# Moving three quarters of one adaLN modulation section from TensorE to VectorE in a hybrid backbone step

## What was changed

The section g2 now comes first in the order of the modulation. Its first three groups (12 steps) are summed by VectorE: for each of the four blocks of a step and each of the two conditioning vectors, one operation multiplies a 128x512 block by a column held per partition and adds it to a 128x512 sum in SBUF. A step is cut in halves of four operations; the first stands in a slot, the second behind the next quarter of the main product. Each of the first twelve slots takes one such step. After four steps TensorE folds the 128 partitions of both sums with two matmuls into a 2x512 row (`vsum`), which ScalarE copies out. The remaining 52 steps stay as they were, two to a slot, and so end in the 38th slot instead of the 32nd.

```diff
--- before.py
+++ after.py
@@ -159,6 +159,7 @@
 H_SCORE, H_ROW = 0, 2048
 H_CARRY = 640
 H_RC = 960
+H_SUM = 960
 F_A, F_B, F_SIL, F_HF = 0, 640, 960, 1280
 G_GATE, G_BIAS, G_LN = 0, 1024, 1536
 HIGH = 2560
@@ -167,7 +168,9 @@
 FIRST_STEPS = 32
 RING = 2
-ADA = [(2, "row", 0), (4, "col", SC), (3, "col", SH), (5, "row", 1)]
+ADA = [(5, "row", 1), (2, "row", 0), (4, "col", SC), (3, "col", SH)]
+V_GROUPS = 3
+V_STEPS = 4 * V_GROUPS
 X_AFTER = {0: 2, 1: 3, 2: 4}
 UNIT_AFTER = {7: 0, 8: 1, 11: 2, 31: 3}
 TURN_AFTER = {0: (0,), 1: (1,), 2: (2, 3), 3: (4,)}
@@ -232,26 +235,34 @@
 def with_modulation(flat):
-    out, done, behind = [], 0, []
+    out, done, behind, second = [], 0, [], None
     for item in flat:
         if item not in (SLOT, INNER):
             out.append(item)
+            if item[0] == "main" and second is not None:
+                out.append(("vada", done // 4, 2 * (done % 4) + 1))
+                done, second = done + 1, None
+                if done % 4 == 0:
+                    behind.append(done // 4 - 1)
             continue
-        last = None
-        if done < ADA_STEPS:
-            out += [("ada", done // 4, done % 4), ("ada", done // 4, done % 4 + 1)]
-            done += 2
-            last = done // 4 - 1 if done % 4 == 0 else None
         if item == SLOT:
             for a in behind:
-                if ADA[a // 4][1] == "col":
+                if a < V_GROUPS:
+                    out += [("vsum", a, 0), ("row_store", a, 0)]
+                elif ADA[a // 4][1] == "col":
                     out.append(("adacol", a, 0))
                 else:
                     out += [("adasum", a, 0), ("row_store", a, 0)]
             behind = []
-        if last is not None:
-            out.append(("adarow", last, 0))
-            behind.append(last)
+        if done < V_STEPS:
+            second = done
+            out.append(("vada", done // 4, 2 * (done % 4)))
+        elif done < ADA_STEPS:
+            out += [("ada", done // 4, done % 4), ("ada", done // 4, done % 4 + 1)]
+            done += 2
+            if done % 4 == 0:
+                out.append(("adarow", done // 4 - 1, 0))
+                behind.append(done // 4 - 1)
     assert done == ADA_STEPS and not behind
     return out
@@ -261,7 +272,7 @@
     used = [0, 0]
     need = {"gate": "A", "score": "AB", "outer": "AB", "outer9": "A", "mix": "AB", "norm": "AB",
-            "vT": "B", "poolmm": "AB", "adasum": "B", "adacol": "A"}
+            "vT": "B", "poolmm": "AB", "adasum": "B", "vsum": "B", "adacol": "A"}
     out = []
     for kind, a, b in flat:
         uses = []
@@ -716,12 +727,12 @@
                 load_unit(a + 3, w_in_b[a + 3])
             elif kind == "main" and b == 2 and a + 3 < N_IN + 2:
                 load_unit(a + 3, w_out_v[0, KG_ORDER[a + 3 - N_IN]])
-            elif kind == "ada":
-                i = 4 * a + b
+            elif kind == "ada" or kind == "vada" and b % 2:
+                i = 4 * a + (b if kind == "ada" else b // 2)
                 if i + RING < ADA_STEPS:
                     load_ada(i + RING)
             elif kind == "row_store":
-                x, k = USES["adasum", a, 0][0]
+                x, k = USES["vsum" if a < V_GROUPS else "adasum", a, 0][0]
                 sp.wait_ge(drained[x], k + 1)
                 sp.dma_start(mod_d[ADA[a // 4][2], :, (a % 4) * 512:(a % 4) * 512 + 512],
                              high[0:2, H_ROW:H_ROW + 512]).then_inc(row_out, 16)
@@ -1178,9 +1189,11 @@
                 act.wait_ge(u_in[0 if a < 2 else 1], 32 if a < 2 else 48)
                 nc.scalar.activation(u_acc[:, a, :], u_acc[:, a, :], ACT.Identity, bias=mv(TT + a, 3),
                                      scale=mv(TT + a, 2)).then_inc(x_normed, 1)
-            elif kind == "adasum":
+            elif kind in ("adasum", "vsum"):
                 x, k = uses[0]
                 act.wait_ge(filled[x], k + 1)
+                if kind == "vsum" and a:
+                    act.wait_ge(row_out, 16 * a)
                 nc.scalar.activation(high[0:2, H_ROW:H_ROW + 512], pair(x, 512)[0:2, :],
                                      ACT.Copy).then_inc(drained[x], 1)
@@ -1519,6 +1532,26 @@
             g = scan_index(a, b) if kind in ("gate", "cum", "score", "outer", "outer9", "mix") else 0
             if kind == "main" and b == 0 and a and a != 2:
                 split_rest(3 if a == 1 else a + 1)
+            elif kind == "vada":
+                i, part = 4 * a + b // 2, b % 2
+                if part == 0:
+                    dve.wait_ge(ada_in[i % RING], 16 * (i // RING + 1))
+                if b == 0 and a:
+                    x, k = USES["vsum", a - 1, 0][0]
+                    dve.wait_ge(filled[x], k + 1)
+                for j in (2 * part, 2 * part + 1):
+                    for c in range(2):
+                        acc = high[:, H_SUM + 512 * c:H_SUM + 512 * c + 512]
+                        block, factor = ring_slot(i)[:, j, :], cond_pad[:, 4 * (b // 2) + j, c:c + 1]
+                        if b == 0 and j == 0:
+                            ins = nc.vector.tensor_scalar(acc, block, factor, None, ALU.mult)
+                        else:
+                            ins = nc.vector.scalar_tensor_tensor(acc, block, factor, acc, ALU.mult, ALU.add)
+                    if j == 3:
+                        ins.then_inc(ada_used, 1)
+                        dve.wait_ge(ada_used, i + 1)
+                    else:
+                        link(ins)
             elif kind == "adacol":
                 x, k = uses[0]
                 grp = a // 4
@@ -1670,7 +1703,7 @@
             nc.vector.tensor_tensor(weight(1, n), src, weight(0, n).bitcast(F32),
                                     ALU.subtract).then_inc(prod_split, 1)
-        xa, ka = USES["adacol", 11, 0][0]
+        xa, ka = USES["adacol", N_ADA - 1, 0][0]
         dve.wait_ge(drained[xa], ka + 1)
         fold_norm(V_LN1, 0, KT)
         stat1 = cols(C_COND, 24 * TT).rearrange("p (t c) -> p t c", t=TT)
@@ -2119,10 +2152,11 @@
                     main_part(a, b)
             elif kind == "ada":
                 i = 4 * a + b
-                if i == 0:
+                if i == V_STEPS:
                     pe.wait_ge(zin_evac, 2)
+                    pe.wait_ge(ada_used, V_STEPS)
                 elif b == 0:
-                    pe.wait_ge(ada_row, a)
+                    pe.wait_ge(ada_row, a - V_GROUPS)
                 pe.wait_ge(ada_in[i % RING], 16 * (i // RING + 1))
                 ada_step(3, ring_slot(i), b, ada_used)
             elif kind == "vT":
@@ -2216,15 +2250,23 @@
                             ins = pair_mm(x, n, c, lo(L_WP + c2 * 256 + blk * P, P),
                                           lo(L_POOLED + c2 * T + c, n), c2 == 0, c2 == 1)
                     ins.then_inc(filled[x], 1)
+            elif kind == "vsum":
+                x, k = uses[0]
+                pe.wait_ge(ada_used, 4 * a + 4)
+                take(x, k)
+                for c in range(2):
+                    ins = mm(pair(x, 512)[0:2, :], cols(C_IND + 2 * c, 2),
+                             high[:, H_SUM + 512 * c:H_SUM + 512 * c + 512], start=c == 0, stop=c == 1)
+                ins.then_inc(filled[x], 1)
             elif kind == "adasum":
                 x, k = uses[0]
-                pe.wait_ge(ada_row, a + 1)
+                pe.wait_ge(ada_row, a + 1 - V_GROUPS)
                 take(x, k)
                 mm(pair(x, 512)[0:2, :], group_sum, high[:, H_ROW:H_ROW + 512],
                    start=True, stop=True).then_inc(filled[x], 1)
             elif kind == "adacol":
                 x, k = uses[0]
-                pe.wait_ge(ada_row, a + 1)
+                pe.wait_ge(ada_row, a + 1 - V_GROUPS)
                 take(x, k)
                 for kk in range(4):
                     ins = mm(pair(x, 8)[:, 2 * kk:2 * kk + 2], high[:, H_ROW + kk * P:H_ROW + (kk + 1) * P],
```

## What the kernel has to compute

```python
mod_ctx = silu(c_ctx) @ w_ada + b_ada          # w_ada: 2048 x (6 * 2048)
mod_lat = silu(c) @ w_ada + b_ada
sh1, sc1, g1, sh2, sc2, g2 = split(mod, 6)
h = x * (1 + sc1) + sh1
z = h @ w_in                                   # q, k, v, g, gate ranks, pooling input: 4128 columns
# gated linear attention, 4 heads, both directions, chunks of 64:
#   b = cumsum(log_a); A = tril((q e^b)(k e^-b)^T); o = A v + (q e^b) S_before
#   S_{n+1} = e^{b_last} S_n + (k e^{b_last - b})^T v
m = concat(o_normed * silu(g), pooled @ w_pool * pool_scale) @ w_out
x = layer_norm(ALPHA * x + g1 * m, ln1_g, ln1_b)
h = x * (1 + sc2) + sh2
gate, up = split(h @ w_gu, 2)                  # 2 * 5632 columns
x = layer_norm(ALPHA * x + g2 * ((silu(gate) * up) @ w_down), ln2_g, ln2_b)
```

## The kernel as it stood

| what | value |
|---|---|
| median of 3 runs | 2711.62 us (2706.84 to 2713.73) |
| profiled execution, own time | 2708.05 us, span 2706.2 us |
| TensorE matmul (PE) | 2637.0 us busy, 97% |
| TensorE weight load (PEld) | 2352.4 us busy, 87% |
| VectorE (DVE) | 1443.2 us busy, 53% |
| ScalarE (ACT) | 897.4 us busy, 33% |
| GpSimd (POOL) | 639.6 us busy, 24% |
| mean granted clock of TensorE | 0.994 of full speed |

### Its profile

The page is one execution under the profiler, slowest core; times in us unless marked ns, Lnnn a source line. Parts: engine busy times, 40 slices in busy tenths (PEclk is TensorE's granted clock), DMA queues, the critical chain, the costliest instruction groups (busy, mean ns, idle before and its releaser), DMA issues.

```text
span 2706.2 us, 37404 instructions
## 1 busy us (share of the span) xinstructions
PE 2637.0 (97%) x16040; PEld 2352.4 (87%) x16040; DVE 1443.2 (53%) x1681; ACT 897.4 (33%) x940; POOL 639.6 (24%) x217
## 2 busy tenths in 40 slices
PE   5999999999999999999999999999999999999997
PEld 3687878797988879999999999999999888888875
DVE  5323332346575458666555545555556444454578
ACT  4333333332311154333333333333333333333343
POOL 0000000000000001434443444344433333333440
PEclk8999999999999999999999999999999999999999
DMA  9775757422463142332233323322334645464576
GB/s 373 285 268 208 275 202 273 158 90 87 181 219 118 63 161 81 109 108 89 92 108 109 94 87 109 109 92 89 109 109 152 242 173 211 173 212 166 207 245 238
DMA packets 179384, 438.11 MB, mean 162 GB/s; under 512 B 9980, under 2 KB 25732, under 8 KB 173076
## 3 DMA queue, kind: packets, MB, share of 16 engines
q1 hardware_dynamic: 176916, 430.48, 46.0%
q10 hardware_dynamic: 2304, 5.24, 0.5%
HBM read 401.83 MB, written 33.85 MB: 161 GB/s over the span
## 4 chain that ended last, share of the span: by engine, by line
PE 79%; DVE 6%; DMA 5%; POOL 4%; ACT 2%; issue 2%; SPq 1%; POOLq 0%; ACTq 0%; DVEq 0%
PE ps L2310 10%; PE ps L2311 10%; PE ps L2312 10%; PE ps L2387 6%; PE ps L2389 6%; PE ps L2388 6%; PE ps L2063 5%; PE ps L2065 5%; PE ps L2064 5%; PE ps L2257 3%; PE ps L2043 3%; PE ps L2259 3%; PE ps L2258 3%; DMA raw_w<-w_gu_b 2%; PE ps L2104 2%
## 5 line engine op out<-in xcount | busy, mean ns | idle before, releaser
L1670 DVE TENSOR_TENSOR w_lo<-raw_w,w_hi 128x1024 fp32r<-128x1024 f32 x264 | 348.2, 1320 | 299.8 <-ACT w_hi L1214 297.5
L1214 ACT ACTIVATE w_hi<-raw_w 128x1024 fp32r<-128x1024 f32 x264 | 270.2, 1054 | 610.5 <-POOL raw_w L954 370.5
L2310 PE MATMUL ps<-x_hi,w_hi 128*128 128x320 f32 x1408 | 436.2, 310 | 2.1 <-DVE x_lo L1750 1.4
L2312 PE MATMUL ps<-x_hi,w_lo 128*128 128x320 f32 x1408 | 435.1, 309 | 0.0
L2311 PE MATMUL ps<-x_lo,w_hi 128*128 128x320 f32 x1408 | 435.0, 309 | 0.0
L1805 DVE TENSOR_TENSOR x_lo<-low,x_hi 128x2560 fp32r<-128x2560 f32 (+2 forms) x55 | 223.6, 4065 | 261.3 <-ACT x_hi L1307 261.3
L945 POOL TENSOR_TENSOR low<-raw_w 128x1024 f32<-128x1024 f32 x41 | 101.2, 2469 | 1094.6 <-DMA raw_w<-w_gu_b 1027.5
L2387 PE MATMUL ps<-w_hi,x_hi 128*128 128x512 f32 x880 | 343.1, 390 | 3.3 <-DVE w_lo L1965 1.9
L2389 PE MATMUL ps<-w_hi,x_lo 128*128 128x512 f32 x880 | 342.4, 389 | 0.0
L2388 PE MATMUL ps<-w_lo,x_hi 128*128 128x512 f32 x880 | 342.4, 389 | 0.0
L2310 PE MATMUL ps<-low_r,w_hi 128*128 128x320 f32 x1072 | 332.0, 310 | 2.3 <-DVE w_lo L1670 1.5
(11 more groups left out here) (239 smaller groups left out, 4358.0 us busy)
## 6 DMA issues: line engine op xcount, KB each, us to landing
raw_w<-w_gu_b SPq DMA_DIRECT2D x180, 512.0 KB, 5.7
low<-w_ada SPq DMA_DIRECT2D x68, 1024.0 KB, 6.9
raw_w<-w_down SPq DMA_DIRECT2D x55, 1024.0 KB, 5.1
low<-hidden_scratch SPq DMA_DIRECT2D x33, 1280.0 KB, 6.0
raw_w<-w_in_b SPq DMA_DIRECT2D x33, 1024.0 KB, 9.1
x_raw<-w_ada SPq DMA_DIRECT2D x25, 1024.0 KB, 15.4
raw_w<-w_out SPq DMA_DIRECT2D x16, 1024.0 KB, 5.2
hidden_scratch<-high SPq DMA_DIRECT2D x44, 320.0 KB, 5.9
```

Of the source, the lines that this page charges most:

```text
L1214: nc.scalar.activation(weight(0, w), src, ACT.Copy).then_inc(prod_hi, 1)
L1670: nc.vector.tensor_tensor(weight(1, n), src, weight(0, n).bitcast(F32), ALU.subtract).then_inc(prod_split, 1)
L2310: mm(out, wh, version(v, 0, k), start=first and k == 0, stop=False)
L2312: ins = mm(out, wl, version(v, 0, k), start=False, stop=last and k == HK - 1)
```

## Forecast, written ahead of the run

The prediction took TensorE to be the limit where the change acts: 11.2 us of steps removed, 3.1 us of folds added, 8.1 us less in sum, with 0.6 us allowed for new waits, giving 2704.1 us, from 2698 to 2711 us.

## Timing with the edit

New time over old: 1.0135, so slower.

The kernel after takes 2745.88 us (median, 2743.46 to 2749.60), the kernel before in the same runs 2710.63 us: 1.0135 times as long, with a 95% interval from 1.0117 to 1.0153. It is 35 us slower, where 7.5 us less were forecast.

What follows compares the result with a forecast made beforehand.

Steps and rivals of the forecast that it cites:

- TensorE's matmul work: Twelve modulation steps removed, 11.2 us, less three more matmuls for folding the groups, 3.1 us: 8.1 us less on TensorE.
- VectorE's time: 96 operations on 128x512 moved to VectorE, estimated at 0.69 us each, 66 us in all.
- The time over which they are spread: VectorE's operations spread over about 250 us, in half steps of 2.8 us next to 7 us stretches of matmuls.
- Idle time on VectorE taken for room: VectorE has idle time for the operations; 0.6 us of new waits, most likely between the first eight chunk products and the ninth.
- The matmuls removed: Twelve modulation steps of four matmuls each leave TensorE, 0.93 us a step, 11.2 us, going almost one to one into the end.
- The way to the other side: Half steps ahead of evacuations TensorE awaits: a third of 24 seen in full adds 22 us, 2726 us; slower has chance 0.12.

## Looking back

### Why the prediction was wrong

The forecast was 2704.1 us, 7.5 us faster; the kernel became 35 us slower, 2745.9 against 2710.6 us. The main cause of the measured outcome is twofold. VectorE's new sums hold up a chain from VectorE over ScalarE to TensorE in the first head's scan, and the fold of each group now runs ahead of the two modulation steps that used to cover its wait. TensorE's longest single wait, 8.06 us, stands behind twelve of the new operations in a row. With the sums cut to 32 of 512 columns (the other columns left out) and the steps put back ahead of the fold, the ratio to the kernel before went from 1.0135 to 1.0038, so these two hold 0.97% of the 1.35%. The sums alone cut gave 1.0097, the order alone put back 1.0108.

**TensorE's matmul work (forecast 8.1 us less): right.** The page shows 90 matmul records fewer, just the 96 that were to go and the 6 that were to come. It was simply not what set the time.

**VectorE's time (forecast 66 us in 96 operations): right in the sum.** After, 90 of them are busy for 63.6 us and the six that start a sum for 2.6 us. One of the 90 lasts 748 ns, and twelve in a row take 8.64 us, 0.72 us each, against an estimate of 0.69 us. The Trainium skill (VectorE: DVE Perf Modes, The TRN2 errata) gives (N+151)/0.96 ns for an fp32 addition of two tensors, 0.69 us at 512 elements; this operation, with a factor held per partition, lasts 8% longer than that here.

**The time over which they are spread (forecast about 250 us): wrong.** The twelve slots in which the kernel before has these steps stand between 145 and 278 us, and after the change the operations start between 139.8 and 290.2 us, so 150 us. VectorE was busy for 109.5 of the 150 us from 140 to 290 us, 73%; with the same 66 us over 250 us it would have been some 60%.

**Idle time on VectorE taken for room (forecast 0.6 us of new waits): this is the step that failed.** TensorE's waits between 130 and 785 us rose by 31 us, from 8.5 to 39.6 us, and 23.4 us of them stand in the first head's scan, where there were none before. Before the change VectorE was busy a third of the time there, but that share is an average over a chain. Its items, ScalarE's items and TensorE's units take turns in a fixed order. Twelve modulation operations, 8.64 us in all, stood between the gate's scan and the running sum that ScalarE waits for, and ScalarE had the evacuation of a finished unit right behind its part of that sum. TensorE waited 8.06 us for that, and 7.35 us at the same place of the other direction, where eight operations of 5.74 us stood in a row. The forecast compared single half steps of 2.8 us with 7 us of matmuls beside them, and looked for new waits most of all ahead of the ninth chunk product, which reads VectorE's result. It did not count how many half steps stand in a row. The nearer deadline was the evacuation at the end of the unit, on another engine. When the half steps were moved behind the running sum, the two waits fell to one of 1.7 us, and one of 9.5 us for the sums themselves came up, at the end of 20 us in which VectorE worked without a pause. The time was 1.0115 of the kernel before: in that stretch VectorE's backlog as such is too long, not only its place.

**The matmuls removed (forecast: worth their full 0.93 us each): wrong, they were partly cover.** Even with VectorE's sums cut short and the old order of the fold, the stretch up to unit 19 (the first 501 us before) is only 8.5 us ahead of the kernel before, where 24 steps less are worth 22.3 us. So 13.8 us are lost there; 3.3 us of it are the two waits between the eighth and ninth chunk product, one in each direction, which the forecast had named and put at 0.6 us. Part of the rest can be the 19.8 us that VectorE's short operations still take. The opposite edit says the same: 22.3 us of matmuls added for nothing in the twelve slots to the kernel after made it only 0.47% slower, about 13 us. In the first stretch 14 of the 22 us came back, and the wait between the chunk products fell from 3.3 to 0.2 us.

**The changed order of the fold: missed in the diff.** The block that emits the two steps moved below the block that emits the fold. A fold reads what ScalarE has just copied or takes banks that VectorE or ScalarE is just emptying, and the two steps had covered 1.9 us of that. After, four folds between 500 and 630 us waited 1.7 to 2.2 us each. Behind two of them, at 567 and 593 us, the clock was lower: sixteen records of steps were busy for 3.64 and 3.39 us instead of 1.92 us. The last one, of 2.2 us, stays with either order. With the steps put back in front, the stretch between units 19 and 24 lost 3.2 us instead of 11.8 us, and the ratio fell from 1.0135 to 1.0108. The intervals of these two just overlap, but the same edit also took 1.0097 to 1.0038 where the sums were cut, and 1.0115 to 1.0084 where the half steps stood behind the running sum.

**TensorE's clock: left out of the sum.** The granted clock was 1.00 from 150 to 320 us before and 0.93 after; from 500 to 660 us it was 0.98 and 0.96. By these rows at most 170 x 0.07 + 160 x (0.04 - 0.02) = 15 us went there. The ledger: 31 us of waits, up to 15 us of clock and 8 us less work make 38 us at most, for the 35.4 us measured at the first units of w_out; part of the low clock lies inside the waits, where it costs nothing (0.78 in 8 us in which TensorE did no work).

**The way to the other side was named, and too small.** The forecast put it at 22 us, a time of 2726 us, if TensorE saw a third of the half steps in full on evacuations that wait for VectorE, and gave a slower kernel 12 in 100. The two longest waits came by that mechanism. The clock, the lost cover and the order of the fold, which came on top, were not in it.

The two causes do not add up: 0.38% and 0.27% alone, 0.97% together. The 0.32% between are about as much as the intervals of the four ratios leave open together (0.31%). The traces show two things that point the same way. With the steps alone put ahead of the fold, TensorE asked earlier for the block of w_ada whose buffer VectorE frees last, and waited 3.6 us for its load; the fold behind it was busy for 3.6 us, at a lower clock, against 1.9 us otherwise. With the sums cut as well, there was no such wait. With the sums cut alone, the stretch between units 19 and 24 lost 15.8 us, four more than after; its trace has a low clock behind folds there too. How much each gives stays open. The remaining 0.38%, with both taken away, was not split further into uncovered waits, VectorE's short operations and clock.

### What to carry to other kernels

An engine that is busy a third of the time has no room by that alone. Take the stretch in which the new work really stands, here 150 us, and count how many pieces stand in a row. Follow each item that would stand behind the new work to the next thing that the bottleneck engine needs from any engine, evacuations at unit ends included, and compare the burst with that deadline. Small matmuls between dependent items also cover latency, so count them at less than their own length until the waits at their place are known to be covered by something else. And read a diff of a schedule for what it reorders, not only for what it moves.

### What the runs showed of the hardware

A wait of 1.74 us ahead of a small product came with a granted clock of 0.57 over the 8 us around it, and the sixteen records of two steps behind it were busy for 3.64 us instead of 1.92. The same picture follows a wait of 1.80 us in the run with short sums. Other waits of this length did not show it: behind one of 1.80 us at 516 us, in the kernel after, the same sixteen records were busy for 1.92 us. What sets the two apart stays open. The Trainium skill (TensorE: Matmul & The Clock Gate, What's actually happening) says that the clock is set by how busy the array has been recently and has two states; that agrees with these falls, which stand around waits and small products here. Time without full activity can so cost twice, once as the wait and once in the matmuls behind it.
